# Value compression, first layer: both block halves in one stationary tile

**Trace summary.** How to read it: one execution, slowest core, us unless ns; L and a number is a source line. 1 busy time by engine, 2 the same in 40 slices (tenths; PEclk the granted TensorE clock), 3 DMA queues, 4 the chain that set the end, 5 groups by cost and what they waited for, 6 DMA issues and landing times.

```text
span 512.3 us, 7079 instructions; the slowest of 8 cores (509.2 to 512.3 us)
## 1 busy us (share of the span) xinstructions
PE 500.2 (98%) x2592; PEld 426.3 (83%) x2592; DVE 354.8 (69%) x527; ACT 316.3 (62%) x490; POOL 56.8 (11%) x73
## 2 busy tenths in 40 slices
PE   8999999999999999999899999999999999999997
PEld 7788788898899888998788888888876888888876
DVE  2811744357844644234899999999999798788897
ACT  3771543346734300135898888888687876766785
POOL 0003300200021000003323310411010000000001
PEclk9899999999899999999999999999999888888899
DMA  7995000386991511023432136925359999999911
GB/s 178 339 329 187 2 1 1 112 296 203 272 302 67 155 41 42 1 70 94 153 145 103 43 125 185 327 94 148 122 171 327 346 339 312 343 339 328 325 44 42
DMA packets 27811, 90.35 MB, mean 176 GB/s; under 512 B 3872, under 2 KB 4512, under 8 KB 27680
## 3 DMA queue, kind: packets, MB, share of 16 engines
q1 hardware_dynamic: 27632, 89.88, 53.9%
q10 hardware_dynamic: 144, 0.00, 0.0%
HBM read 89.35 MB, written 0.52 MB: 175 GB/s over the span
## 4 chain that ended last, share of the span: by engine, by line
PE 77%; DVE 11%; ACT 5%; issue 3%; DMA 2%; POOL 1%; SPq 0%; DVEq 0%; ACTq 0%; POOLq 0%
PE ps L315 23%; PE ps L317 22%; PE ps L316 22%; DVE w_lo L304 3%; PE ps L1432 3%; DVE probs_t_lo L1367 2%; DMA x_turned<-in_x_t 2%; DVE probs L1354 2%; PE ps L1445 1%; PE ps L1444 1%; PE ps L1096 1%; ACT w_hi L296 1%; DVE probs L1362 1%; ACT probs_t_hi L1314 1%; ACT probs L1302 1%
## 5 line engine op out<-in xcount | busy, mean ns | idle before, releaser
L304 DVE TENSOR_TENSOR w_lo<-stage,w_hi 128x1024 fp32r<-128x1024 f32 (+2 forms) x147 | 177.5, 1229 | 33.3 <-ACT w_hi L296 32.3
L296 ACT ACTIVATE w_hi<-stage 128x1024 fp32r<-128x1024 f32 (+2 forms) x147 | 151.0, 1039 | 75.6 <-PE ps L317 64.8
L315 PE MATMUL ps<-w_hi,h_hi 128*128 128x512 f32 (+2 forms) x152 | 57.1, 376 | 0.6 <-DVE h_lo L511 0.6
L316 PE MATMUL ps<-w_lo,h_hi 128*128 128x512 f32 (+2 forms) x152 | 56.6, 372 | 0.0
L317 PE MATMUL ps<-w_hi,h_lo 128*128 128x512 f32 (+2 forms) x152 | 56.6, 372 | 0.0
L315 PE MATMUL ps<-w_hi,own_t_hi 128*128 128x512 f32 (+1 forms) x128 | 52.3, 409 | 0.7 <-DVE own_t_lo L1579 0.3
L317 PE MATMUL ps<-w_hi,own_t_lo 128*128 128x512 f32 (+1 forms) x128 | 51.6, 403 | 0.0
L316 PE MATMUL ps<-w_lo,own_t_hi 128*128 128x512 f32 (+1 forms) x128 | 51.5, 402 | 0.0
L1314 ACT ACTIVATE probs_t_hi<-ps 128x512 fp32r<-128x512 f32 x56 | 32.5, 595 | 14.7 <-PE ps L1445 10.0
L1367 DVE TENSOR_TENSOR probs_t_lo<-ps,probs_t_hi 128x512 fp32r<-128x512 f32 x56 | 37.1, 683 | 1.5 <-ACT probs_t_hi L1314 1.3
L1302 ACT ACTIVATE probs<-probs,least 128x640 f32<-128x640 f32 (+2 forms) x48 | 36.8, 770 | 1.4 <-DVE least L1354 1.4
(11 more groups left out here) (232 smaller groups left out, 995.8 us busy)
## 6 DMA issues: line engine op xcount, KB each, us to landing
stage<-in_weights SPq DMA_DIRECT2D x139, 512.0 KB, 13.7
x_rows<-in_x SPq DMA_DIRECT2D x8, 512.0 KB, 14.0
x_turned<-in_x_t SPq DMA_DIRECT2D x7, 512.0 KB, 12.6
stage<-in_weights SPq DMA_DIRECT2D x4, 304.0 KB, 4.7
w1k<-in_w_k SPq DMA_DIRECT2D x1, 1152.0 KB, 9.6
stage<-in_weights SPq DMA_DIRECT2D x2, 384.0 KB, 8.0
x_turned<-in_x_t SPq DMA_DIRECT2D x2, 256.0 KB, 4.9
stage<-in_weights SPq DMA_DIRECT2D x2, 256.0 KB, 6.3
```

What stands on the lines that cost most here:

```text
L296: self.nc.scalar.activation(self.hi[u % self.PAIRS][:, 0:self.U.width(u)], self.stage(u), ACT.Copy)\
L304: self.nc.vector.tensor_tensor(self.lo[u % self.PAIRS][:, 0:w], self.stage(u), self.hi[u % self.PAIRS][:, 0:w].bitcast(F32), ALU.subtract)\
L315: nc.tensor.matmul(out, a[0], b[0], start=start, stop=False)
L316: nc.tensor.matmul(out, a[0], b[1], start=False, stop=False)
```

**Starting point.**

| | before |
|---|---|
| time, median of 3 runs | 500.37 us (499.58 to 504.81) |
| profiled execution, slowest core | 512.3 us span |
| TensorE matmul busy | 500.2 us (98% of the span) |
| VectorE busy | 354.8 us (69%) |
| ScalarE busy | 316.3 us (62%) |
| mean granted TensorE clock, cores | 0.951 to 0.955 |

**Task.**

```python
def compress_blocks(src, pe, w1, w2):   # src: (B,S,G,d) -> (B,G,Nc,d); here S=1024, G=2, Nc=63
    n_cmp = (S - CMP_LEN) // CMP_STRIDE + 1          # CMP_LEN 32, CMP_STRIDE 16
    idx = jnp.arange(n_cmp)[:, None] * CMP_STRIDE + jnp.arange(CMP_LEN)[None, :]
    blocks = src[:, idx] + pe[:, None, :]
    blocks = blocks.transpose(0, 3, 1, 2, 4).reshape(B_, G, n_cmp, CMP_LEN * d)
    return jax.nn.gelu(blocks @ w1) @ w2

    k_cmp = compress_blocks(k_c, pe_k, w1_k, w2_k)   # d = 96
    v_cmp = compress_blocks(v_c, pe_v, w1_v, w2_v)   # d = 64
```

**Change tried.** A block of 32 tokens is two chunks of 16. Before, the matmuls of the first half read columns 0 to 65 and those of the second half columns 1 to 66, with different weights, into the same 64 rows of PSUM. After, the weights of token pair r of both halves stand side by side in one stationary tile of 128 columns, and 8 matmuls read columns 0 to 65 only. Rows 0 to 63 of PSUM hold the first half's sums, rows 64 to 127 those of the second half. ScalarE copies the second half's rows, from column 1 on, to SBUF, and VectorE adds the first half's rows, which shifts by one chunk; the sum holds the bias in column 64. GELU then reads the sum in SBUF. The weights keep their size in memory and are ordered anew on the host.

```diff
--- before.py
+++ after.py
@@ -813,10 +813,11 @@
         self.kw = K.place("kw", [DK, NG, WKEYS], F32, x + 12.75)
         self.vc = K.place("vc", [P, NG, CMP_STRIDE // 2, CMPC], F32, x + 8.375)
         self.w1k = K.place("w1k", [DK, CMP_LEN, DK], F32, x + 12.75)
-        self.w1v = K.place("w1v", [P, CMP_LEN // 2, DV], F32, x + 24.75)
+        self.w1v = K.place("w1v", [P, CMP_STRIDE // 2, 2 * DV], F32, x + 24.75)
         self.w2k, self.w2v = K.place("w2k", [DK, DK], F32, x + 28.75), K.place("w2v", [DV, DV], F32, x + 29.125)
         self.gk, self.gv = K.place("gelu_k", [DK, NG, NCMP], F32, x + 29.375), K.place("gelu_v", [DV, NG, NCMP], F32, x + 29.875)
-        self.bias = K.place("pe_bias", [P, 2], F32, x + 30.375)
+        self.bias = K.place("pe_bias", [P, 1], F32, x + 30.375)
+        self.sum_v = K.place("hidden_v", [DV, NG, NB + 1], F32, x + 30.875)
         self.pe_k, self.pe_v = K.place("pe_k", [DK, CMP_LEN], F32, x + 30.5), K.place("pe_v", [P, CMP_LEN // 2], F32, x + 30.75)
         K.ks_hi, K.ks_lo = K.pair("ks_split", [DK, NG, SEQ], h)
         K.q_hi, K.q_lo = K.pair("nq_split", [DK, NH, P], h + 16)
@@ -831,6 +832,7 @@
         self.pe_copied, self.hidden = sem("pe_copied"), K.cmp_hidden
         self.loaded, self.zeroed = K.t_landed[1], sem("cmp_zeroed")
         self.biased, self.active = sem("cmp_biased"), sem("cmp_active")
+        self.later_out = sem("cmp_later_half_out")
         self.mapped, self.high, self.low = sem("cmp_mapped"), sem("cmp_high"), sem("cmp_low")
         self.ks_high, self.ks_low = sem("ks_high"), sem("ks_low")
         self.q_turned, self.q_high, self.q_low = sem("nq_turned"), sem("nq_high"), sem("nq_low")
@@ -850,7 +852,7 @@
         self.done = {j[0]: n + 1 for n, j in enumerate(self.jobs)}
         self.done.update((t, self.done[self.FIRST - 1]) for t in range(self.FIRST))
         self.hid_k = K.ps[0:DK, self.HID_K, 0:NG * CMPN].rearrange("p (g n) -> p g n", g=NG)
-        self.hid_v = K.ps[0:DV, self.HID_V, 0:NG * CMPN].rearrange("p (g n) -> p g n", g=NG)
+        self.hid_v = K.ps[:, self.HID_V, 0:NG * CMPN].rearrange("p (g n) -> p g n", g=NG)
         self.out_k = K.ps[0:DK, self.MAP_K, 0:NG * NCMP]
         self.out_v = K.ps[0:NCMP, self.MAP_V, 0:NG * DV]
         self.cmp_cols = slice(WKEYS, WKEYS + NCMP)
@@ -939,10 +941,12 @@
             S.split_high(act, u + S.PAIRS)
         for g, u in enumerate(range(self.w0, self.w1)):
             S.split_high(act, u + S.PAIRS)
+            if g == 1:
+                act.wait_ge(self.hidden, 2)
+                nc.scalar.activation(self.sum_v[:], self.hid_v[DV:2 * DV, :, 1:NB + 2], ACT.Copy).then_inc(self.later_out, 1)
             act.wait_ge(self.biased, 1 + g)
-            hidden, active, rows = ((self.hid_k, self.gk, DK), (self.hid_v, self.gv, DV))[g]
-            nc.scalar.activation(active[:], hidden[:, :, 0:NCMP], ACT.Gelu_apprx_tanh, bias=self.bias[0:rows, g:g + 1])\
-                .then_inc(self.active, 1)
+            hidden, active, bias = ((self.hid_k, self.gk, self.bias[0:DK, :]), (self.sum_v, self.gv, self.sum_v[:, 0, NB:NB + 1]))[g]
+            nc.scalar.activation(active[:], hidden[:, :, 0:NCMP], ACT.Gelu_apprx_tanh, bias=bias).then_inc(self.active, 1)
             if g == NG - 1:
                 nc.scalar.activation(K.one_exp[:], K.gain_pre[:, 0:1], ACT.Exp, scale=0.0)
             for h in range(2):
@@ -998,9 +1002,12 @@
                     nc.vector.tensor_tensor(dst, src, row, ALU.mult).then_inc(self.keyed, 1)
         for g, u in enumerate(range(self.w0, self.w1)):
 
-            hidden, rows = ((self.hid_k, DK), (self.hid_v, DV))[g]
             dve.wait_ge(self.hidden, g + 1)
-            nc.vector.tensor_copy(self.bias[0:rows, g:g + 1], hidden[:, 0, NB:NB + 1]).then_inc(self.biased, 1)
+            if g == 0:
+                nc.vector.tensor_copy(self.bias[0:DK, :], self.hid_k[:, 0, NB:NB + 1]).then_inc(self.biased, 1)
+            else:
+                dve.wait_ge(self.later_out, 1)
+                nc.vector.tensor_tensor(self.sum_v[:], self.hid_v[0:DV, :, 0:NB + 1], self.sum_v[:], ALU.add).then_inc(self.biased, 1)
             S.split_low(dve, u + S.PAIRS)
             dve.wait_ge(S.used, u + 1)
             for h in range(2):
@@ -1097,9 +1104,8 @@
         m.then_inc(self.hidden, 1)
         window_keys(0, self.w0)
 
-        for l in range(0, CMP_LEN, 2):
-            c, r = divmod(l // 2, CMP_STRIDE // 2)
-            m = nc.tensor.matmul(self.hid_v, self.w1v[:, l // 2, :], self.vc[:, :, r, c:c + CMPN], start=(l == 0), stop=(l == CMP_LEN - 2))
+        for r in range(CMP_STRIDE // 2):
+            m = nc.tensor.matmul(self.hid_v, self.w1v[:, r, :], self.vc[:, :, r, 0:CMPN], start=(r == 0), stop=(r == CMP_STRIDE // 2 - 1))
         m.then_inc(self.hidden, 1)
         pe.wait_ge(self.keyed, self.copies[4])
         window_keys(1, self.w0 + 1)
@@ -1903,8 +1909,8 @@
     shared["gain_ffn"] = np.ascontiguousarray(np.asarray(inputs["norm_ffn_pre"])[0].reshape(NK, P).T)
     w1 = np.asarray(inputs["cmp_w1_k"])[0].reshape(CMP_LEN, DK, DK)
     shared["w1_k"] = np.ascontiguousarray(w1.transpose(1, 0, 2))
-    w1 = np.asarray(inputs["cmp_w1_v"])[0].reshape(CMP_LEN // 2, 2 * DV, DV)
-    shared["w1_v"] = np.ascontiguousarray(w1.transpose(1, 0, 2))
+    w1 = np.asarray(inputs["cmp_w1_v"])[0].reshape(2, CMP_STRIDE // 2, 2 * DV, DV)
+    shared["w1_v"] = np.ascontiguousarray(w1.transpose(2, 1, 0, 3).reshape(2 * DV, CMP_STRIDE // 2, 2 * DV))
     shared["pe_k"] = np.ascontiguousarray(np.asarray(inputs["cmp_pe_k"])[0].T)
     pe = np.asarray(inputs["cmp_pe_v"])[0].reshape(2, CMP_STRIDE // 2, 2, DV)
     shared["pe_v"] = np.ascontiguousarray(pe.transpose(2, 3, 0, 1).reshape(P, -1))
```

**After the run.** Run time stayed within half a per cent, down by 0.42%.

| | before | after |
|---|---|---|
| time, median of 12 runs each | 500.19 us | 498.83 us |
| ratio of the two | | 0.9958, 95% interval 0.9939 to 0.9978 |

The ratio, taken from runs that alternate, is worth 500.19 x 0.0042 = 2.1 us (1.1 to 3.1). It leaves out three executions of the changed kernel in which two cores had a lower granted clock (0.94) and took 516 to 517 us; the two medians hold all runs and lie closer together.

A forecast was written before the change was run, and what follows sets the result against it. The prediction took TensorE, busy 98% of the span, to set the pace; 500.4 us less 1.8 us of value matmuls, with the added work off the path, gave 498.6 us. It predicted 498.7 us, 8 times in 10 between 497.0 and 500.9.

The forecast's parts named there:

- The step of a matmul doesn't follow the stationary width: Value matmuls on TensorE: step stays at 0.118 us with 128 stationary columns, as it did up to 96.
- a recorded 195 ns load might set the step: Value matmuls: the wider weight load sets the step at 0.195 us, leaving a 0.65 us gain; no separate chance given.
- The size of the gain: Value matmuls on TensorE: 16 of 32 steps go, 16 x 0.118 = 1.9 us; 1.8 us expected.
- The copy and the addition lie off the path: ScalarE and VectorE before the GELU: added work delays it some 0.6 us, with 7 us of slack.
- The rival: ScalarE's copy delays later weight splits, TensorE waits as attention opens: 1.8 us lost, about 1 us more, 501.4 us; no separate chance.
- The gain passes to the end nearly whole: Window keys, query transposes and attention start earlier by what TensorE saved; 1.8 us reaches the end, giving 498.6 us.

**Why the prediction was right, and where its sum was off.**

**The main cause.** The kernel became faster by 2.1 us (1.1 to 3.1), as TensorE, busy 98% of the span, has 16 recorded matmuls less to make in a stretch in which it alone sets the pace. The stretch between the window keys around them shrank from 4.02 to 1.88 us. With all else as in the changed kernel and its value matmuls made twice, so that their number is the old one, the stretch came back to 3.70 us and the time to 0.9975 (0.9950 to 0.9999) of the kernel before; made four times, to 7.33 us and 1.0061 (1.0030 to 1.0092). The stretch shows the cause; of the two times only the second is clear of the changed kernel's 0.9958.

**The time, 498.7 us, and the direction.** The prediction was a gain of 1.8 us, far below 1%. Measured: 498.83 us, a ratio of 0.9958. The chance of 0.95 for a change within 1% lay on the right case. That the two times agree within 0.2 us is in part luck: the ratio puts the changed kernel at 500.19 x 0.9958 = 498.1 us, and the gain was 2.1 us, not 1.8.

**The step of a matmul doesn't follow the stationary width.** The prediction read this up to 96 columns, carried it to 128, and held against it that a recorded 195 ns load might set the step, which would have left a gain of 0.65 us. It was right: 1.81/16 = 0.113 us a step, though one load is now recorded with 188 ns instead of 136.

**The size of the gain.** The prediction took all 3.77 us of the 64-column stretch as 32 equal steps of 0.118 us and half of them as the gain. This term was mis-sized: the steps are 0.113 us and give 1.81 us, and beside them the change took away what the borders of the narrow series cost, where the weight loads sat idle for 0.22 and 0.18 us in the timeline before. That is worth 0.32 us and wasn't counted: with half of the narrow matmuls and nothing else changed the stretch was 2.20 us, with the same number of wide ones 1.88 us.

Between the stretch and attention two more differences, which the prediction didn't have, leave another 0.12 us. The kernel before, core 7:

```profile
235.82 0.87 ACT L950 ACTIVATE kw_hi<-kw 96x320 fp32r<-96x320 f32 x2 [5.62 <-DVE kw L1008]
...
236.60 0.25 ACT L954 ACTIVATE kw_hi<-ps 96x126 fp32r<-96x126 f32 x1
...
239.43 1.28 DVE L1021 TENSOR_TENSOR nq_split_lo<-ps,nq_split_hi 96x512 fp32r<-96x512 f32 x2 [0.20 <-ACT nq_split_hi L959]
...
240.92 0.82 DVE L1354 CUSTOM_DVE_ANT_0 probs<-ps,d_win 128x640 f32<-128x640 f32 x1 [0.20 <-issue]
```

and the changed kernel, core 7:

```profile
229.88 0.87 ACT L954 ACTIVATE kw_hi<-kw 96x320 fp32r<-96x320 f32 x2 [4.36 <-DVE kw L1015]
...
230.77 0.27 ACT L958 ACTIVATE kw_hi<-ps 96x126 fp32r<-96x126 f32 x1
...
233.63 1.28 DVE L1028 TENSOR_TENSOR nq_split_lo<-ps,nq_split_hi 96x512 fp32r<-96x512 f32 x2 [0.20 <-ACT nq_split_hi L963]
...
234.84 0.81 DVE L1360 CUSTOM_DVE_ANT_0 probs<-ps,d_win 128x640 f32<-128x640 f32 x1
```

The first is a loss. From the first window-key matmul of group 1 to VectorE's operation at 239.43, or 233.63, it took 11.40 us before and 11.56 us after, and 0.11 us of the difference lies between ScalarE's two operations above, 0.78 us from start to start before and 0.89 us after. The second is a gain. VectorE's first operation of attention waited 0.20 us for "issue" before and doesn't now, 1.49 us from start to start against 1.21. Both go with the copy and the addition, whatever TensorE does: all four kernels that have them show 11.54 to 11.56 and 1.21 us, the kernel before and the one with half of the narrow matmuls 11.40 and 1.49 us. Why is open. Together 2.14 - 0.16 + 0.28 = 2.26 us, which is the 16.91 - 14.65 us by which attention starts earlier.

**The copy and the addition lie off the path.** Right: TensorE never waits for them, and what goes with them behind the stretch is the net 0.12 us above, on the side of the gain. The GELU was delayed by 1.24 us relative to TensorE, twice the 0.6 us predicted. Copy and addition alone, with the split ended in time, delay it by 0.69 us; the prediction left out that in the changed kernel the copy waits for a weight split of 1.04 us ahead of it on ScalarE. With the copy made eight times the stretch to attention was unchanged at 14.64 us and the time 0.9940 (0.9916 to 0.9963) of the kernel before. The rival, that the later weight splits come late and cost 1 us net, would have needed a delay beyond the 4.36 us of idle time that ScalarE still has behind the copy; even the 2.2 us of seven more copies fit into it.

**The gain passes to the end nearly whole.** Right as far as it can be seen. From VectorE's first operation of attention to its first one that writes y behind attention all kernels, before, after and the experiments, need 141.8 to 142.0 us on all cores. In the feed-forward layer the granted clock differs between executions, so there only the times speak: with the value matmuls made four times attention started 3.16 us later than before the change, and the time grew by 3.1 us (1.5 to 4.7). By their intervals some loss on the way isn't excluded.

**What to carry to other kernels.**

When two matmul series read the same moving data shifted by a few columns and each fills at most 64 stationary columns, put their weights side by side and add the shifted halves afterwards: here a float32 matmul over 132 moved columns stepped at 0.113 us with 64, 96 or 128 stationary columns alike, so half as many took about half the time. The copy and the addition that this needs are free only if the engines that make them have idle time before the sum is read; look for it in the timeline, and mind what stands ahead of them in program order. Look also for idle time of the weight loads at the borders of a narrow series: here it came with the width of the tile, whatever the number of matmuls.

**What the runs showed of the hardware.**

A 128-row, 64-column tile between 96-column ones opened a gap on both sides: the first load started 0.24 us behind the last matmul's start and not together with it, and the loads were idle for 0.18 us behind the series. Tiles of 96 and of 128 columns followed one another without it. The matmuls of the second value layer, with 64 rows and 63 columns behind 96-column ones, open with such a gap in the kernel before and in all others, here core 7 before:

```profile
236.28 0.30 PEld L1122 LDWEIGHTS ps<-w2v,gelu_v 64*63 64x63 f32 x4 [0.18 <-issue]
```

By the Trainium skill, TensorEngine Tiling (Array Packing), section Key Properties, a change of the tiling mode drains TensorE. Its section Available Configurations lists 128x64 as one of the modes. The trace agrees with a cost of that kind, 0.32 us for both borders, but shows no mode, so it is not shown that this is the reason.

One float32 load of weights is recorded with 136 ns for 64 columns, 188 ns for 128, and loads of either kind follow one another every 113 ns behind moving tiles of 132 columns.
